# Second expert pair in the other four PSUM banks, with its gather in halves, one more home for weights, and the bias product joined to a later add-back

## What was changed

- The second pair's gate and up sums go to banks 4 to 7, and the transposes of the first pair to banks 0 to 3. The gather of the second pair is split: four column blocks ahead of the first pair's last unit, four after the second pair's second unit. The transposes of the first pair's hidden values come after the second pair's fourth unit.
- Unit 6 of the first pair lands in a place that is used once, made of the regions `r_rv` and `r_gate`, in three transfers; the ring's turn moves by one, so that the second pair's first unit takes the home that the first pair's last unit had.
- The bias product loses its own group. It is summed into the add-back of pair 1, with its operands filled up with zeros to 128 rows.
- The first trip of ScalarE's and VectorE's loops is written out, and the counts of `added` fall by 4.

```diff
         root_tok, r_tok = (cut(r_rq, rt + 348 + 2 * i, (2,)) for i in range(2))
-        wgtT = cut(r_rq, rt + 352, (TOK,), EXPERTS)
+        wgtT = cut(r_rq, rt + 352, (TOK,))
...
         par = region(N_PARAM)
-        b_dn = cut(region(D), 0, (D,), EXPERTS)
+        b_dn = cut(region(D), 0, (D,))
         at_con = cursor[0]
...
-        hit = r_gate[:, 0:2 * TOPK * EXPERTS].rearrange("p (t r e) -> p t r e", t=2, r=TOPK)
+        hit = root[:, 0:2 * TOPK * EXPERTS].rearrange("p (t r e) -> p t r e", t=2, r=TOPK)
         soft = region(40)
...
+        def split_place(x, lo, hi):
...
+            at = 2048 * x + lo
+            return r_rv[:, at:at + hi - lo] if at < 3072 else r_gate[:, at - 3072:at - 3072 + hi - lo]
...
         def first_place(j):
...
                 return spare[1], spare_landed[1], 16
-            dst, arrived = homes[j if j < 4 else j - 1]
+            dst, arrived = homes[{0: 0, 1: 1, 2: 2, 3: 3, 5: 4, 7: 5}[j]]
             return dst, arrived, 16
...
             if isinstance(m, int):
-                turn_no = 12 * m + q + 7
+                turn_no = 12 * m + q + 6
                 dst, arrived = homes[turn_no % 8]
                 return dst, arrived, 16 * (turn_no // 8 + 1)
-            turn_no = 12 * odd + q + 7
+            turn_no = 12 * odd + q + 6
             dst, arrived = homes[turn_no % 8]
...
             nc.gpsimd.memset(v_meta, 0.0).then_inc(zeros_set, 1)
+            nc.gpsimd.memset(b_dn, 0.0).then_inc(bias_zeros, 1)
             for h in range(RH):
...
                 nc.gpsimd.tensor_tensor(half, half, sq[:, h % 2, TOK:2 * TOK], ALU.add).then_inc(ret_halved, 1)
...
+            pool.wait_ge(rscored, RH)
+            pool.wait_ge(meta_scored, 1)
+            nc.gpsimd.memset(wgtT, 0.0).then_inc(bias_zeros, 1)
...
             def first_units():
-                for j in range(8):
+                for j in (0, 1, 2, 3, 4, 5, 7):
                     if j < 3:
...
                     else:
-                        sp.wait_ge(proj_done, 2 * min(NU, 33 + 2 * (j - 5) + 1))
+                        sp.wait_ge(proj_done, 2 * (33 + (j - 5) + 1))
                     dst, arrived, _ = first_place(j)
...
                     if q == 0:
+                        sp.wait_ge(proj_done, 2 * NU)
+                    elif q == 1:
...
+                        sp.wait_ge(logit_folded, 1)
+                        src = both_experts_source(0, 6)
+                        for x, (lo, hi) in ((0, (0, 2048)), (1, (0, 1024)), (1, (1024, 2048))):
+                            sp.dma_start(split_place(x, lo, hi), src[:, x, lo:hi]).then_inc(split_landed, 16)
                         sp.wait_ge(u2_turned, 2)
-                    elif q < 5:
-                        sp.wait_ge(gu_used, q)
+                    elif q < 6:
+                        sp.wait_ge(gu_used, q - 1)
                     elif q < 8:
-                        sp.wait_ge(gu_used, q + 1)
+                        sp.wait_ge(gu_used, 2 * q - 6)
                     else:
...
                     dst, arrived, _ = place(0, q)
-                    if q < 2:
+                    if q < 4:
                         sp.dma_start(dst.rearrange("p (o n) -> p o n", o=2), both_experts_source(1, q)).then_inc(arrived, 16)
...
-            def gate_up_both(j, home, columns):
...
-                w = landed_unit(home)
+            def gate_up_both(j, home, columns, bank=GATE):
...
+                if home is None:
+                    pe.wait_ge(split_landed, 48)
+                else:
+                    w = landed_unit(home)
                 for b in range(4):
...
                         at = x * 2048 + b * 512
-                        last = mm(ps[half, GATE + b], columns[:, j, half], w[:, at:at + 512], start=(j == 0), stop=(j == 7))
+                        last = mm(ps[half, bank + b], columns[:, j, half], split_place(x, b * 512, b * 512 + 512) if home is None else w[:, at:at + 512], start=(j == 0), stop=(j == 7))
                 last.then_inc(gu_used, 1)
...
-            def gate_up(i, where, columns):
+            def gate_up(i, where, columns, bank=GATE):
...
                         for x, half in enumerate(halves):
-                            last = mm(ps[half, GATE + b], columns[:, j, half], w[x][:, at:at + 512],
+                            last = mm(ps[half, bank + b], columns[:, j, half], w[x][:, at:at + 512],
                                       start=(j == 0), stop=(j == 7))
...
-            def turn_hidden(n, bank):
+            def turn_hidden(n):
...
                 for c in range(16):
-                    last = turn(ps[:, bank + c // 4, (c % 4) * P:(c % 4 + 1) * P], gu_raw[:, c], ident)
+                    last = turn(ps[:, GATE + c // 4, (c % 4) * P:(c % 4 + 1) * P], gu_raw[:, c], ident)
                 last.then_inc(gu_turned, 1)
...
                 pe.wait_ge(selw_ready, m + 1)
-                pe.wait_ge(added, 4 * m + 3)
+                if not (isinstance(m, int) and m == 0):
+                    pe.wait_ge(added, 4 * m - 1)
                 for t in range(2):
...
-            def add_back(groups, weights, columns):
...
+            def add_back(m, with_bias=False):
...
+                if with_bias:
+                    pe.wait_ge(bdown_in, 16)
                 for b in range(4):
-                    if not (isinstance(groups, int) and groups + b < 2):
-                        pe.wait_ge(added, groups + b - 1)
+                    if not (isinstance(m, int) and 4 * m + b < 2):
+                        pe.wait_ge(added, 4 * m + b - 1)
                     for c in range(2):
                         at = (2 * b + c) * P
-                        last = mm(add_ps[:, b % 2, c], weights[:, at:at + P], columns, start=True, stop=True)
+                        if with_bias:
+                            mm(add_ps[:, b % 2, c], b_dn[:, at:at + P], wgtT, start=True, stop=False)
+                        last = mm(add_ps[:, b % 2, c], e_out[:, at:at + P], selwT, start=not with_bias, stop=True)
                     last.then_inc(summed, 1)
...
                         pe.wait_ge(xe_ready, 1)
-                    gate_up_both(j, first_place(j), xeT)
+                    gate_up_both(j, first_place(j) if j != 6 else None, xeT)
...
                 pe.wait_ge(sel_ready, 2)
-                gather(DOWN)
+                for c in range(4):
+                    last = gather_rows(DOWN, c)
+                last.then_inc(half_gathered, 1)
                 gate_up_both(7, first_place(7), xeT)
...
+            def second_gate_up():
+                pe.wait_ge(half_ready, 2)
+                for j in range(2):
+                    gate_up_both(j, place(0, j), xeT_1, DOWN)
+                pe.wait_ge(raw_copied, 2)
+                for c in range(4, KC):
+                    last = gather_rows(GATE - 1, c)
+                last.then_inc(gathered, 1)
+                for j in (2, 3):
+                    gate_up_both(j, place(0, j), xeT_1, DOWN)
                 pe.wait_ge(xe_ready, 2)
-                turn_hidden(0, DOWN)
...
-            def second_gate_up():
-                for j in range(2):
-                    gate_up_both(j, place(0, j), xeT_1)
-                for i in range(1, 4):
-                    gate_up(i, lambda q: place(0, q), xeT_1)
-                pe.wait_ge(up_biased, 1)
-                pe.wait_ge(bdown_in, 16)
-                add_back(0, b_dn, wgtT)
+                turn_hidden(0)
+                for i in (2, 3):
+                    gate_up(i, lambda q: place(0, q), xeT_1, DOWN)
...
                 pe.wait_ge(act_ready, m + 1)
-                if not (isinstance(m, int) and m == 0):
+                if isinstance(m, int) and m == 0:
+                    pe.wait_ge(raw_copied, 4)
+                else:
                     pe.wait_ge(eout_ready, 2 * m)
...
                     down_both(landed_unit(place(m, 8, odd)), 0, 0)
-                    turn_hidden(m + 1, GATE)
+                    turn_hidden(m + 1)
                     for n in range(1, 4):
...
                     down(0, [landed_unit(place(m, 8 + x, odd)) for x in range(2)])
-                    turn_hidden(m + 1, GATE)
+                    turn_hidden(m + 1)
                     down(1, [landed_unit(place(m, 10 + x, odd)) for x in range(2)])
...
                 pe.wait_ge(eout_ready, 2 * m + 2)
-                add_back(4 * m + 4, e_out, selwT)
+                add_back(m, isinstance(m, int) and m == 1)
...
             act.dma_start(con[:, N_CONST_EARLY:N_CONST], consts[:, N_CONST_EARLY:N_CONST]).then_inc(late_in, 16)
-            act.dma_start(b_dn, b_down).then_inc(bdown_in, 16)
+            act.wait_ge(bias_zeros, 1)
+            act.dma_start(b_dn[0:EXPERTS], b_down).then_inc(bdown_in, 16)
             query(0)
...
             act.wait_ge(wgt_turned, 1)
-            A(wgtT, ps[0:EXPERTS, WT, 0:TOK], ACT.Copy).then_inc(wgtT_ready, 1)
...
-            def raw_gate(n):
+            act.wait_ge(bias_zeros, 2)
```

(44 more changed lines are left out.)

## The program it belongs to

```python
def moe_ffn(u, w_router, b_router, w_gate_up, b_gate_up, w_down, b_down):
...
    logits = (t @ w_router + b_router).astype(jnp.float32)
    top_logit, top_idx = lax.top_k(logits, TOP_K)
    top_w = jax.nn.softmax(top_logit, axis=-1)
...
    def expert_block(args):
        rows, e = args
        xb = t_pad[rows]
        gu = xb @ w_gate_up[e] + b_gate_up[e]
        gate, up = jnp.split(gu, 2, axis=-1)
        gate = jnp.minimum(gate, SWIGLU_LIMIT)
        up = jnp.clip(up, -SWIGLU_LIMIT, SWIGLU_LIMIT)
        act = (up + 1.0) * gate * jax.nn.sigmoid(SWIGLU_ALPHA * gate)
        return act @ w_down[e] + b_down[e]
...
    out = out.reshape(n_rows, D_MODEL) * row_w[:, None].astype(out.dtype)
    y = jnp.zeros((n + 1, D_MODEL), out.dtype).at[row_tok].add(out)[:n]
```

## Where the time went without the edit

| what | value |
|---|---|
| time, median of 3 | 1263.1 us (1260.18 to 1263.9) |
| the profiled execution's own time | 1263.77 us |
| its span | 1261.6 us |
| mean granted TensorE clock | 0.982 |
| TensorE (PE) busy | 1181.1 us, 94% |
| VectorE (DVE) busy | 305.3 us, 24% |
| ScalarE (ACT) busy | 133.1 us, 11% |
| data moved by DMA | 446.36 MB, mean 354 GB/s |

### One profiled run, no edit

The page is one execution under the profiler, slowest core; times in us unless marked ns, Lnnn a source line. Parts: engine busy times, 40 slices in busy tenths (PEclk is TensorE's granted clock), DMA queues, the critical chain, the costliest instruction groups (busy, mean ns, idle before and its releaser), DMA issues.

```text
span 1261.6 us, 14178 instructions
## 1 busy us (share of the span) xinstructions
PE 1181.1 (94%) x5825; PEld 648.5 (51%) x5825; DVE 305.3 (24%) x554; ACT 133.1 (11%) x270; POOL 3.6 (0%) x10
## 2 busy tenths in 40 slices
PE   9999999999999999988898989898988989898988
PEld 7877788888643434434342424343443424242433
DVE  2145222312312412213030303122121303030322
ACT  2233311101200000101010000000010101000000
POOL 0000000000000000000000000000000000000000
PEclk9999998999999999999999999899999999999999
DMA  9722232336599999999999999999999999999996
GB/s 380 324 101 100 103 115 87 134 134 265 208 423 407 424 418 428 428 426 429 428 430 427 430 428 429 429 427 430 428 430 427 430 429 428 429 427 430 427 421 258
DMA packets 37585, 446.36 MB, mean 354 GB/s; under 512 B 3984, under 2 KB 5136, under 8 KB 6064
## 3 DMA queue, kind: packets, MB, share of 16 engines
q1 hardware_dynamic: 36928, 443.63, 84.2%
q10 hardware_dynamic: 624, 2.25, 0.5%
HBM read 444.81 MB, written 1.05 MB: 353 GB/s over the span
## 4 chain that ended last, share of the span: by engine, by line
PE 66%; DMA 29%; issue 2%; DVE 2%; SPq 0%; ACT 0%; DVEq 0%; POOL 0%; ACTq 0%; POOLq 0%
DMA ring<-in_w_down 29%; PE ps L493 20%; PE ps L786 18%; PE ps L808 10%; PE ps L752 5%; PE ps L843 3%; PE ps L775 3%; PE ps L829 1%; DVE arena L1381 1%; PE ps L795 1%; PE ps L803 0%; PE ps L625 0%; SPq L420 0%; PE ps L552 0%; PE ps L567 0%
## 5 line engine op out<-in xcount | busy, mean ns | idle before, releaser
L786 PE MATMUL ps<-ring,arena 128*64 128x512 f32 x1424 | 428.2, 617 | 32.9 <-DMA ring<-in_w_gate_up 32.9
L493 PE MATMUL ps<-arena,ring 128*128 128x256 f32 (+1 forms) x1184 | 268.3, 383 | 1.1 <-DVE arena L1265 1.1
L786 PEld LDWEIGHTS ps<-ring,arena 128*64 128x64 f32 x1424 | 138.6, 142 | 220.0 <-issue 220.0
L493 PEld LDWEIGHTS ps<-arena,ring 128*128 128x128 f32 x1184 | 221.3, 190 | 38.9 <-issue 6.6
L786 PE MATMUL ps<-arena 128*64 128x512 f32 x464 | 205.2, 594 | 5.5 <-DMA ring<-in_w_gate_up 5.5
L808 PE MATMUL ps<-ring,arena 128*64 128x512 f32 x672 | 201.5, 600 | 9.2 <-DMA ring<-in_w_down 9.2
L1364 DVE COPY arena<-ps 128x1024 f32<-128x1024 f32 x16 | 19.6, 1224 | 416.2 <-PE ps L786 413.9
L808 PE MATMUL ps<-arena 128*64 128x512 f32 x224 | 102.1, 609 | 18.6 <-DMA ring<-in_w_down 18.6
L786 PEld LDWEIGHTS ps<-arena 128*64 128x64 f32 x464 | 61.2, 136 | 95.3 <-issue 87.9
L808 PEld LDWEIGHTS ps<-ring,arena 128*64 128x64 f32 x672 | 66.2, 138 | 67.9 <-issue 67.9
L1095 ACT ACTIVATE arena<-ps 128x1024 f32<-128x1024 f32 x16 | 16.4, 1023 | 599.1 <-PE ps L786 567.3
(11 more groups left out here) (202 smaller groups left out, 568.9 us busy)
## 6 DMA issues: line engine op xcount, KB each, us to landing
ring<-in_w_gate_up SPq DMA_DIRECT2D x96, 2048.0 KB, 27.4
ring<-in_w_down SPq DMA_DIRECT2D x47, 2048.0 KB, 26.1
arena<-in_w_gate_up SPq DMA_DIRECT2D x32, 2048.0 KB, 26.9
ring<-in_mix_w SPq DMA_DIRECT2D x37, 1024.0 KB, 5.5
arena<-in_w_down SPq DMA_DIRECT2D x16, 2048.0 KB, 21.8
ring<-in_w_down SPq DMA_DIRECT2D x2, 1024.0 KB, 29.7
arena<-in_consts ACTq DMA_DIRECT2D x1, 1424.0 KB, 11.7
arena<-in_xT SPq DMA_DIRECT2D x2, 544.0 KB, 4.2
```

The source lines that it names most:

```text
L493: last = mm(ps[:, PROJ + half, 0:rhs.shape[-1]], w[:, k, half * P:(half + 1) * P], rhs, start=(k == 0), stop=(k == KC - 1))
L786: last = mm(ps[half, GATE + b], columns[:, j, half], w[x][:, at:at + 512], start=(j == 0), stop=(j == 7))
```

## Forecast, written ahead of the run

The weight stream at 428 GB/s was taken to bound the kernel from about 346 us. TensorE's net 3.8 us, or the stream's 4.6 us if the slow clock also went, gave about 4.1 us less: 1259.0 us, between 1256.8 and 1262.0.

## On the chip

About level: a run takes 0.46% less time than it did.

The changed kernel takes 1256.97 us (median of 5 runs, 1255.58 to 1257.62) against 1263.1 us (median of 5 runs, 1260.14 to 1263.9). The ratio is 0.9954, with a 95% interval of 0.9939 to 0.9969. By the ratio that is 5.8 us less, with bounds of 3.9 and 7.7 us; the two medians lie 6.1 us apart. The profiled execution took 1257.31 us and has a span of 1255.5 us.

What follows compares the result with a forecast made beforehand.

Steps and rivals of the forecast that it cites:

- The stream binds at 428 GB/s afterwards: From about 346 us to the end the weight stream binds the kernel, with DMA engines fully busy from 500 us onwards.
- TensorE has slack: In the stretch bound by the weight stream, an earlier change counts only as far as the stream gets ahead.
- The lead of the stream: One unit more, issued at about 332 us, fills the hole at 338 to 346 us; gain at most 4.9 us.
- a small hole near 371 us: A new hole, as nothing is freed by unit 6; it cuts the stream's gain from 4.9 to about 4.6 us.
- The hole near 441 us: At 356 GB/s the next issue, at 440.64 us, waits for TensorE; what counts is how much earlier TensorE arrives.
- 3.8 us from the waits and the bias group: TensorE before 441 us: loses a 1.24 us copy wait and 3.83 us bias product, gains about 1.4 us wait; net 3.8.
- the slow clock: First down product, 8.73 against 7.02 us for 32 matmuls; if this goes too, the stream limits the gain, 4.6 us.
- The rival: Joined bias product and queued VectorE copies delay pair 1; stream dry some 6 us, about 1267 us; slower by over 0.3%: 0.06.

## Looking back

### Why the prediction was right, and what it mis-sized

It forecast 1259.0 us, 4.1 us less, and the time fell by 5.8 us (3.9 to 7.7) to 1256.97 us. The direction and the mechanism hold. Two terms were too small, and one came out right only because two errors cancelled.

**The main cause.** From about 346 us the kernel is bound by its weight stream at 428 GB/s, and the change lets this stream run 5.3 us ahead by 450 us: 106.59 MB moved against 104.32 MB. It takes two parts that need each other. One more place fills the hole at 338 to 346 us (93 GB/s became 387), and an earlier TensorE keeps the places coming, so that the lead isn't given back. Shown by taking them apart: with the place alone the ratio to the kernel before was 1.0000 (0.9988 to 1.0012), without the place 0.9979 (0.9969 to 0.9990), with both 0.9954 (0.9939 to 0.9969). The last two intervals meet at 0.9969; the traces are clearer, with leads of -1.2, 2.8 and 5.3 us at 450 us, each corrected for when the mixer ended. The -1.2 us hold some loss by a lower TensorE clock as well (0.79 from 404 to 420 us), but with the place alone the lead was already 0.0 us at 396 us, and with that clock brought back to 1.00 the ratio was still 0.9993 (0.9981 to 1.0005).

**The stream binds at 428 GB/s afterwards, and TensorE has slack.** Right. The rate is 428 GB/s from 500 to 560 us before and after. Leaving the 3.0 us of bias product out of pair 1 changed nothing that can be measured (ratio 0.9964, 0.9950 to 0.9978). The Trainium skill, "DMA: Bandwidth & Descriptors", section "Where 436 GB/s comes from", puts the ceiling of the ports into SBUF at 435 GB/s; the 428 GB/s of this trace agree with it. That section of the Trainium skill also has the HBM side bind transfers from HBM at about 358 GB/s; the 428 GB/s of this core, which runs alone, lie above that, and here the measurement decides.

**The lead of the stream: at most 4.9 us, about 4.6 after a small hole near 371 us.** Right in its number, and partly by luck. The lead was 4.7 us at 368 us and 4.5 us by 420 us. But the new hole, put at some 0.3 us, cost 2.0 us (319 GB/s from 368 to 376 us) and left a lead of 2.8 us. What brought it back was not forecast: TensorE's earlier releases closed two dips of the kernel before, 375 GB/s from 376 to 384 us and 400 GB/s from 384 to 396 us, worth 1.8 us together. With everything but the extra place these dips were closed too (430 and 421 GB/s), and with the place alone they were not (313 and 400 GB/s).

**The hole near 441 us limits the gain to what TensorE gains.** Half right, and this is where the size was lost. The prediction took TensorE's gain as one limit there and the stream's lead of 4.6 us as the other. But this hole was itself a loss of about 1.1 us (393, 356 and 418 GB/s in three windows of 4 us against 428). TensorE came 5.17 us earlier, more than the stream's lead of 4.3 us at 434 us, so the hole closed and its time was added to the lead: 5.3 us by 450 us. So the second limit was the lead plus the old hole, 4.3 + 1.1 = 5.4 us, and not the lead alone. Worked out afterwards, the traces of all seven altered kernels bear this out: the lead at 450 us is, within 0.4 us, the smaller of two values: how much earlier TensorE gives the release near 440 us, and the lead at 434 us plus 1.1 us (all corrected for when the mixer ended). With everything but the extra place the second is the smaller, 1.7 + 1.1 us against 5.2 us of TensorE, and 2.8 us were measured. With TensorE held back it is the first, 1.1 us against 3.9 + 1.1 us, and 1.4 us were measured. That TensorE sets the stream there was shown by holding it back: with 4.1 us of idle products ahead of the first down product the stream stood for 3.6 us between 434 and 442 us and the ratio rose to 0.9979 (0.9968 to 0.9990).

**TensorE: 3.8 us from the waits and the bias group, and perhaps the slow clock.** The first part measured 3.53 us (the first down product starts at 404.57 instead of 408.10 us). The second was left at a "perhaps", so that the forecast held only a part of it, and it came in full: the product took 7.09 us instead of 8.73 us. The prediction did not say why the clock was low. The 32-row products ahead of it bring it: with idle products of 128 rows in that place the clock was 1.00 and the down product took 7.02 us; with 32 rows, nothing else changed, 0.89 and 8.70 us. In all, the three traces with 32-row products there have the low clock (0.89, 0.79, 0.89), and the five without do not (1.00). The change removes these products from there, which its 128 rows alone would also have done: with the old bias group filled up to 128 rows the product took 7.07 us. What that is worth in time wasn't settled: in the traces the stream's lead rose by 1.6 and 2.2 us with 128 rows, but 0.9992 (0.9980 to 1.0005) with 32 rows and 0.9979 (0.9968 to 0.9990) with 128 overlap, and so do 1.0000 and 0.9993 for the place alone and for the place with 128 rows.

**The rival: the joined bias product and the queued copies push pair 1 back, the stream runs dry, 1267 us.** Did not happen. The add-back of pair 1 did grow, from 3.9 to 6.9 us, but the stream ran at 428 GB/s from 450 to 500 us and kept its lead of 5.3 us until 560 us.

**What stays open.** The span fell by 6.1 us while the bytes moved say 5.3 us at 450 us and 5.1 us at 1200 us. The last down weights that TensorE waits for landed at 1224.84 instead of 1230.92 us, so the missing 1.0 us is not in the bytes moved; why these weights landed that much earlier is not shown. Over the seven altered kernels the span fell by between 0.1 us less and 2.4 us more than the lead at 1200 us says. So the lead explains the gain to within some 2 us in a single trace, and the medians of the kernel before in other sets of runs, 1262.26 and 1262.47 us instead of 1263.1 us, show that part of the 6.1 us may be spread.

### What to carry to other kernels

When a stream of transfers binds, count the bytes moved up to a moment and follow the lead over the kernel before through the windows; a lead won early is given back wherever the stream next waits for a place. So an added buffer and an earlier consumer have to be planned together: here each alone gave 0 and 2.6 us, and both gave 5.8 us. Where a stream waits for its consumer, the gain is the smaller of how much earlier the consumer comes and the stream's lead plus the hole that was there; don't leave the hole out. And look for the other dips that earlier releases close: two of them, 1.8 us, made up here for a new hole of 2.0 us.

### What the runs showed of the hardware

TensorE's granted clock fell although it was busy all the time. Windows of the kernel before with only the extra place added, where the 32-row bias group runs from 402.97 to 407.53 us and the down product behind it takes 9.62 us:

```profile
398.00:402.00 4.00, 4.00 (x22) 1.34 (x20) 0.00 (x0) 0.00 (x0) 0.00 (x0) 1.00 0.99 422
402.00:406.00 4.00, 4.00 (x19) 2.45 (x16) 1.40 (x3) 1.02 (x1) 0.00 (x0) 0.99 1.01 430
406.00:410.00 4.00, 4.00 (x10) 1.43 (x10) 2.86 (x6) 0.00 (x0) 0.00 (x0) 0.50 1.00 426
410.00:414.00 4.00, 4.00 (x16) 1.20 (x14) 0.82 (x1) 0.00 (x0) 0.00 (x0) 0.66 1.03 442
414.00:418.00 4.00, 4.00 (x24) 1.74 (x21) 0.00 (x0) 0.00 (x0) 0.00 (x0) 1.00 0.97 414
```

TensorE was busy for all 20 us, and yet ran at 0.50, the lower of its two levels (1.2 GHz instead of 2.4), in the window in which the 32-row products end and the down product begins; from 414 us on it was back at 1.00. The changed kernel with nine idle products added ahead of the first down product is the controlled pair. The nine took the same 4.12 us with 32 rows and with 128, and behind them the clock was 0.89 and 1.00 from 404 to 420 us. So 128 rows, of which all but 32 can be zeros, cost TensorE nothing here and kept the clock up. The Trainium skill, "TensorE: Matmul & The Clock Gate", section "Why this matters for your kernels", says that a single product with 32 rows takes the time of one with 128; the 4.12 us of both agree. That page of the Trainium skill, in "What's actually happening", ties the clock to how busy the engine has been; here the busy time of the nine products was equal, and only their rows differed, so the measured clock does not follow from busy time alone.
